# Weight panels of two half sums for fours of groups, a low part split one group later, and compression weights issued from SyncE

## The chip, the core and the metric

One core of a Trainium2 chip runs one program. The metric is the device time of one execution in microseconds (us), median of three runs. Engines are named as the profile names them: PE (TensorE matmuls), PEld (its weight loads), DVE (VectorE), ACT (ScalarE), POOL (GpSimd) and SP (SyncE, which only issues DMAs here).

## What is computed

A stack of six layers on 256 tokens of width 1024, preceded by 16 meta tokens (272 columns in all), in float32: an attention layer (called A0 in the kernel), an mLSTM layer (B), an HGRN2 layer (C), a second attention layer (A1), and then two "second" layers (S0, S1), each with three branches of attention, a merge of the branches and a gated per-layer embedding. Cut to the parts that the change touches:

```python
def mlstm_branch(u, w_in, ...):                       # layer B; w_in is 1024 x 8208
    q, k, v, ig, fg, og, z = _split(u @ w_in, B_SIZES)  # 1024, 1024, 2048, 8, 8, 2048, 2048 columns
    qk = silu(causal_conv(concatenate([q, k]), conv_w, conv_b))
    ...
def compress(kv, pe, w1, w2):                         # layers S0, S1; w1 is 32 x 64 x 128, for k and for v
    hid = gelu(einsum('bnlgd,ldf->bngf', blocks, w1))
...
    up = einsum('bsnw,nwd->bsnd', branches, w_up[i])
    x = x + sum(gates * up, axis=2) @ w_out[i]        # end of layers S0, S1
    x = x + (p[i] @ w_ple[i]) * sigmoid(rmsnorm_2(x, ple_norm_g[i]) @ w_ple_gate[i])
```

## The kernel before

**Groups and panels.** Every projection is cut into groups: 128 output columns for all tokens, summed in one PSUM bank over 8 chunks of 128 input rows. A chunk takes three matmuls, high weights by high tokens, high by low and low by high (`product`, L983), since a float32 number is kept as a rounded high part and a low part; a group is 24 matmuls. Weights come in panels of 1024 rows by 256 columns, 1 MB, which serve two groups (`column_panels`, L373). The raw panel lands in one of two raw buffers (`NSLOT`), ACT writes its high part (L1392) into one of two high buffers, in two halves of four chunks, and DVE subtracts to get the low part (L1824), in the same halves.

**What sets the order.** Each engine runs its own program in order; semaphores alone tie them. SP issues the panels' DMAs in the order of the panels (`load`, L897), each as soon as the low part of the panel two before is cut, so that its raw buffer is free. The program of every engine goes from group to group through `Turns`: at a group's turn an engine first does the later stages of the groups before it (lag 5 down to lag 1) and then the group's own (lag 0). When a group opens a panel, ACT and DVE cut the next panel at that turn (`opened`); the first half of the high part waits until PE has used the first half of the panel two before (`half_used`), the second until that panel is done (`projected`). PE may start a group when the panel's low halves are cut, the tokens' low parts are there and the bank is empty (`proj.take`, four banks in turn).

**The mLSTM layer.** After the 16 gate columns (one panel of 136 columns) come 16 groups of q and k, called the conv part below: DVE evicts each (L1838, lag 0), ACT applies the first tap (L1458, lag 1), DVE the other three (L1912, lag 2). Then 16 groups of v, the value part: DVE evicts, PE turns the block by three transposes (L1039, lag 1), ACT copies (L1426). Then og and z, two groups each per head.

**The end of S0 and S1.** Three times eight `up` groups (4 chunks, 12 matmuls), the third time (b = 2) with the sum of the branches: DVE gates the group (L1994) and adds (L1999), ACT rounds the sum (L1502) and DVE makes its low part (`split_lo`, L2139), the last at lag 1, so ahead of the next group's own stage. Eight `out` groups read these parts, then eight `ple_gate` groups with `ple` groups between them.

**The compression weights** (two DMAs of 1 MB, rows of 512 bytes into 64 partitions) are issued by ACT at the start of `second_layer` (L1766).

## Time and profile before

| | |
|---|---|
| median of 3 runs (lowest, highest) | 1626.11 us (1623.82, 1628.59) |
| profiled execution: own time, span | 1625.37 us, 1622.6 us |
| busy in the span | PE 1528.5 us (94%), DVE 1164.0 (72%), ACT 871.0 (54%), POOL 281.2 (17%) |
| mean DMA rate over the span | 128 GB/s |
| chain that ended last, by engine | PE 63%, DVE 21%, ACT 7%, issue 3%, DMA 3% |

The shares of busy time are an average over stages. A busy PE may still run slowly: PEclk is the share of its full clock (2.4 GHz) that it was granted, and a stretch at 0.5 is one at 1.2 GHz. The chain follows the last instruction back, step by step, to whatever released it.

### The profile page before, as it was taken

How to read it: one execution, taken by the hardware profiler on the slowest of the kernel's cores; microseconds unless marked ns; L12 is line 12 of the kernel's file. 1: busy time of each engine (PE TensorE's matmuls, PEld its weight loads, DVE VectorE, ACT ScalarE, POOL GpSimd, SP SyncE). 2: the span in 40 equal slices, each digit the busy share in tenths (PEclk: the TensorE clock that was granted, in tenths of full speed). 3: DMA queues.
4: the chain of work that ended last, by engine and by line, in shares of the span. 5: the costliest groups of instructions: out<-in, count | busy, mean ns of one | idle time of the engine just before them, and what ended most of it. 6: DMA issues, size and time to landing. Idle time of an engine off the chain costs nothing.

```text
span 1622.6 us, 29485 instructions
## 1 busy us (share of the span) xinstructions
PE 1528.5 (94%) x11936; PEld 1423.7 (88%) x11936; DVE 1164.0 (72%) x2067; ACT 871.0 (54%) x1737; POOL 281.2 (17%) x269
## 2 busy tenths in 40 slices
PE   7999889999999998989899999999898999999986
PEld 6978889888999988789788989899898989999986
DVE  6796784577767887356966788776876689876874
ACT  5765564455647433455754346666454345676453
POOL 2122120122203023011222210122012111112011
PEclk9999989999999999999999999999999999999998
DMA  7422456443355522154239455434548464433531
GB/s 205 130 79 69 126 153 151 113 104 108 117 169 156 157 79 70 35 123 137 79 92 198 111 134 157 126 117 135 172 156 166 131 149 138 141 120 117 202 130 52
DMA packets 258224, 207.07 MB, mean 128 GB/s; under 512 B 76862, under 2 KB 250769, under 8 KB 257962
## 3 DMA queue, kind: packets, MB, share of 16 engines
q1 hardware_dynamic: 249322, 200.80, 43.8%
q10 hardware_dynamic: 8768, 4.40, 1.7%
q8 instruction: 94, 1.54, 0.4%
q14 instruction: 40, 0.33, 0.1%
HBM read 204.14 MB, written 1.05 MB: 126 GB/s over the span
## 4 chain that ended last, share of the span: by engine, by line
PE 63%; DVE 21%; ACT 7%; issue 3%; DMA 3%; SPq 1%; POOL 1%; ACTq 0%; POOLq 0%; DVEq 0%
PE psum L948 61%; DVE weights_lo L1824 8%; ACT weights_hi L1392 3%; DMA weights<-in_b_w_in 2%; PE psum L1104 2%; DVE neg_max L2160 1%; DVE arena L1994 1%; SPq L902 1%; DVE arena L1878 1%; ACT normed_hi L1493 1%; DVE residual L1961 1%; DVE squares L2156 1%; DVE arena L1999 1%; ACT squares L1491 1%; DVE arena L1838 1%
## 5 line engine op out<-in xcount | busy, mean ns | idle before, releaser
L948 PE MATMUL psum<-normed_hi,weights_hi 128*128 128x272 f32 (+1 forms) x2000 | 598.4, 299 | 16.7 <-DVE weights_lo L1824 12.8
L948 PE MATMUL psum<-normed_hi,weights_lo 128*128 128x272 f32 (+1 forms) x2000 | 576.3, 288 | 0.0
L948 PE MATMUL psum<-normed_lo,weights_hi 128*128 128x272 f32 (+1 forms) x2000 | 575.7, 288 | 0.0
L1824 DVE TENSOR_TENSOR weights_lo<-weights,weights_hi 128x1024 fp32r<-128x1024 f32 (+1 forms) x374 | 460.6, 1272 | 81.8 <-ACT weights_hi L1392 81.2
L1392 ACT CAST weights_hi<-weights 128x1024 fp32r<-128x1024 f32 (+1 forms) x374 | 373.6, 1039 | 132.2 <-PE psum L948 66.3
L948 PEld LDWEIGHTS psum<-normed_hi,weights_hi 128*128 128x128 f32 x2000 | 384.1, 192 | 32.8 <-issue 25.8
L948 PEld LDWEIGHTS psum<-normed_lo,weights_hi 128*128 128x128 f32 x2000 | 383.9, 192 | 1.6
L948 PEld LDWEIGHTS psum<-normed_hi,weights_lo 128*128 128x128 f32 x2000 | 384.0, 192 | 0.0
L948 PE MATMUL psum<-arena_rounded,weights_hi 128*128 128x256 f32 (+1 forms) x1536 | 291.7, 291 | 14.8 <-DVE arena L1994 8.4
L948 PEld LDWEIGHTS psum<-arena_rounded,weights_hi 128*128 128x128 f32 x1536 | 244.2, 193 | 19.7 <-DVE arena L1994 8.8
L948 PE MATMUL psum<-arena 128*64 128x128 f32 (+13 forms) x1976 | 243.7, 305 | 12.2 <-DVE arena L2397 10.9
L948 PEld LDWEIGHTS psum<-arena 128*128 128x128 f32 (+7 forms) x1976 | 177.5, 168 | 62.4 <-issue 21.4
L948 PE MATMUL psum<-arena_rounded,weights_lo 128*128 128x256 f32 (+1 forms) x768 | 220.2, 287 | 0.0
L948 PEld LDWEIGHTS psum<-arena_rounded,weights_lo 128*128 128x128 f32 x768 | 148.0, 193 | 0.0
L2611 POOL TENSOR_TENSOR squares<-squares 128x256 f32<-128x256 f32 (+1 forms) x63 | 49.0, 777 | 367.5 <-ACT squares L1491 367.4
L1838 DVE TENSOR_TENSOR arena<-psum,rstd 128x256 f32<-128x256 f32 (+1 forms) x136 | 57.5, 427 | 58.0 <-PE psum L948 53.6
L2652 POOL TENSOR_TENSOR squares<-squares,den 128x1024 f32<-128x1024 f32 (+4 forms) x40 | 52.9, 1323 | 211.4 <-DVE den L2187 76.7
L948 PE MATMUL psum<-weights_hi,normed_hi 128*128 128x256 f32 (+1 forms) x272 | 79.8, 293 | 0.0
L1580 ACT ACTIVATE squares<-squares,neg_max 128x256 f32<-128x256 f32 (+3 forms) x160 | 69.7, 437 | 16.9 <-DVE exp_sink L2169 10.9
L948 PE MATMUL psum<-weights_lo,normed_hi 128*128 128x256 f32 (+1 forms) x272 | 76.2, 280 | 0.0
L948 PE MATMUL psum<-weights_hi,normed_lo 128*128 128x256 f32 (+1 forms) x272 | 76.1, 280 | 0.0
L1491 ACT ACTIVATE squares<-residual 128x256 f32<-128x256 f32 (+1 forms) x72 | 30.6, 425 | 82.0 <-DVE residual L1961 70.1
(272 smaller groups left out, 1811.9 us busy)
## 6 DMA issues: line engine op xcount, KB each, us to landing
weights<-in_w_in SPq DMA_DIRECT2D x56, 1024.0 KB, 5.4
weights<-in_b_w_in SPq DMA_DIRECT2D x32, 1024.0 KB, 8.8
weights<-in_c_w_in SPq DMA_DIRECT2D x16, 1024.0 KB, 5.6
weights<-in_a_w_in SPq DMA_DIRECT2D x12, 1024.0 KB, 5.1
weights<-in_w_up SPq DMA_DIRECT2D x12, 1024.0 KB, 5.0
weights<-in_w_in SPq DMA_DIRECT2D x34, 256.0 KB, 4.6
weights<-in_a_w_in SPq DMA_DIRECT2D x32, 256.0 KB, 4.6
weights<-in_a_w_out SPq DMA_DIRECT2D x8, 1024.0 KB, 5.1
```

The lines of the kernel that those rows point to most:

```text
L902: do.dma_start(dst, src).then_inc(*weights_in[t % NSLOT].mark("panel", t, k))
L948: return do.matmul(out, lhsT, rhs, start=start, stop=stop, skip_group_check=True)
L1104: ins = do.transpose(turn_ps[0:kn, j * nb + kb, 0:rows], S[:, j, k0:k0 + kn], C("ident")[0:rows, 0:rows])
L1392: do.copy(hi(p)[:, c, :], raw(p)[:, c, :]).then_inc(*hi_cut.mark(t, x))
L1491: do.activation(sq[:, g.m, g.t0:g.t0 + g.n], x, ACT.Square).then_inc(*squared.mark(g.key))
L1493: do.activation(halves_at(g)[0], x, ACT.Copy, scale=g.gain[:, g.m:g.m + 1]) \
L1580: ins = do.activation(S[:, j, :], S[:, j, :], ACT.Exp, bias=nm[:, j:j + 1], accum_out=den[:, j:j + 1])
L1824: do.tensor_tensor(lo(p)[:, c, :], raw(p)[:, c, :], hi(p)[:, c, :].bitcast(F32), ALU.subtract) \
L1838: do.tensor_tensor(dst, proj.of(g.key)[g.rows, 0:g.n], rstd[g.rows, 0:g.n], ALU.mult) \
L1878: do.scalar_tensor_tensor(g.dst, g.dst, 1.0, gate_tmp.of(g.key)[:, 0:g.n], ALU.add, ALU.mult) \
L2611: do.tensor_tensor(sq[:, 0, at], sq[:, 0, at], sq[:, g.m, at], ALU.add).then_inc(*square_sums.mark(g.key))
L2652: ins = do.tensor_tensor(S, S, den.unsqueeze(2).broadcast_to([rows, n, K]), ALU.mult)
```

## The change

Three parts.

1. The weights of the mLSTM's conv and value parts come in panels of 512 rows by 512 columns, still 1 MB (`split_panels`). Two of them, part 0 (chunks 0 to 3) and part 1 (chunks 4 to 7), serve four groups. At the first group's turn PE takes four banks and sums chunks 0 to 3 of all four groups (48 matmuls), then chunks 4 to 7 of the first; at the turns of the other three only their chunks 4 to 7 follow (12 matmuls each). The first group's turn cuts part 1, the second group's turn cuts part 0 of the next four (`opens`). The high buffer of part 0 is free after its 48 matmuls, that of part 1 at the end of the four.
2. In the third round of `up` groups the low part of a group is made after the next group has been evicted and added, instead of before; the last one's at the turn of the first `out` group.
3. The compression weights are issued by SP among the panels: for S0 behind the last `out` panel of A1 and behind the first panel of S0, for S1 behind the second and the third `ple_gate` panel of S0, the first of them after a wait for the last `out` group of S0 (whose buffers they overwrite).

```diff
@@ -165,6 +165,7 @@
         self.layer, self.name, self.m, self.kind, self.src = layer, name, m, kind, src
         self.dst, self.arg, self.n, self.t0, self.cols, self.turned = dst, arg, n, t0, cols, turned
         self.rows, self.chunks, self.x0, self.on, self.gain = rows, chunks, x0, on, gain
+        self.parts, self.four = None, None
         self.pair, self.ahead = None, ()
         self.panel, self.opens, self.by_chunks, self.split_ahead = None, False, False, False
 
@@ -172,7 +173,7 @@
 class Panel:
     def __init__(self, at, chunks, cols, moves):
         self.at, self.chunks, self.cols, self.moves = at, chunks, cols, moves
-        self.end = None
+        self.end, self.part = None, None
 
 
 LAGS = (5, 4, 3, 2, 1)
@@ -382,6 +383,21 @@
                 at = c0 + x // per * width
                 src = W[:, at:at + width].rearrange("(c p) n -> p c n", p=P)
                 add_panel(chunks, width, lambda raw, s=src: [(raw, s)], own)
+
+        def split_panels(W, c0, groups):
+
+            for x in range(0, len(groups), 4):
+                own = groups[x:x + 4]
+                at = c0 + x * P
+                halves_ = []
+                for part in range(2):
+                    src = W[part * 4 * P:(part + 1) * 4 * P, at:at + 4 * P].rearrange("(c p) n -> p c n", p=P)
+                    p = add_panel(4, 4 * P, lambda raw, s=src: [(raw, s)], [])
+                    p.part, p.end = part, own[-1].key
+                    halves_.append(p)
+                for y, g in enumerate(own):
+                    g.cols, g.parts, g.four = slice(y * P, y * P + P), halves_, own
+                    g.panel, g.opens = halves_[min(y, 1)], y < 2
 
         def apart_panels(W, c0, groups):
             for x in range(0, len(groups), 4):
@@ -590,8 +606,8 @@
                     [o_lo[:, c, :] for c in range(x * DC, x * DC + DC)])
             lay.out = [out_groups(lay, f"out{x}", ("o", name, x), 0, N1, then if x else None, gain) for x in range(2)]
             column_panels(W, 4096, lay.gates, width=136)
-            column_panels(W, 0, lay.lin_groups)
-            column_panels(W, 2048, lay.v_groups)
+            split_panels(W, 0, lay.lin_groups)
+            split_panels(W, 2048, lay.v_groups)
             for h in range(8):
                 column_panels(W, 4112 + 256 * h, lay.og_groups[2 * h:2 * h + 2])
                 column_panels(W, 6160 + 256 * h, lay.z_groups[2 * h:2 * h + 2])
@@ -886,6 +902,12 @@
 
             return slice(0, p.chunks // 2), slice(p.chunks // 2, p.chunks)
 
+        def used_up(p, first):
+
+            if p.part == 0 or first and p.part is None:
+                return half_used, p.at
+            return projected, p.end
+
         def arrival(p):
 
             return weights_in[p.at % NSLOT], "panel", p.at, len(p.moves(raw(p))) - 1
@@ -909,6 +931,16 @@
                 sp.wait_ge(dve_step, lay.name, "oa")
                 do.dma_start(lay.w_ple, io["w_ple_2"][lay.i].rearrange("(c p) n -> p c n", p=P)) \
                     .then_inc(*w_ple_in.mark(lay.name))
+
+            def compression(lay, kv):
+
+                if lay is S0:
+                    sp.wait_ge(attended, "A1", len(A1.units) - 1)
+                else:
+                    sp.wait_ge(added, S0.out[7].key)
+                do.dma_start(lay.cmp_w1[lay.half[kv]],
+                             io["cmp_w1_v_2" if kv else "cmp_w1_k_2"][lay.i].rearrange("l d f -> d l f")) \
+                    .then_inc(*cmp_w1_in.mark(lay.name, kv))
 
             do.dma_start(xin, io["x"].rearrange("o (a p) d -> p (o a) d", p=P)).then_inc(*tokens_in.mark("x"))
             do.dma_start(xmeta[0:META, :], io["meta"]).then_inc(*tokens_in.mark("meta"))
@@ -935,6 +967,11 @@
                     if t == lay.out[0].panel.at:
                         per_layer(lay)
                 load(t)
+                for kv in range(2):
+                    if t == (A1.out[6], S0.i_q[0])[kv].panel.at:
+                        compression(S0, kv)
+                    if t == S0.gates[2 + 2 * kv].panel.at:
+                        compression(S1, kv)
             sp.wait_ge(copied_act, "result", 2)
             sp.wait_ge(copied_dve, "result", 3)
             do.dma_start(io["out"].rearrange("o (a p) d -> p (o a) d", p=P), out_sb).then_inc(*stored.mark("result"))
@@ -948,7 +985,7 @@
                 return do.matmul(out, lhsT, rhs, start=start, stop=stop, skip_group_check=True)
 
             def project(g):
-                bank = None if g.pair or g.by_chunks else proj.take(pe, g.key)
+                bank = None if g.pair or g.by_chunks or g.parts else proj.take(pe, g.key)
                 if g.kind == "start":
                     pe.wait_ge(tokens_in, "meta")
                     do.transpose(bank[:, 0:META], xmeta[0:META, g.m * P:g.m * P + P], C("ident")[0:META, 0:META])
@@ -966,6 +1003,15 @@
                     return
                 if g.by_chunks:
                     return
+                if g.parts:
+                    if g is g.four[0]:
+                        for x in g.four:
+                            bank = proj.take(pe, x.key)
+                            for c in range(4):
+                                product(x, bank, c)
+                    for c in range(4, 8):
+                        product(g, proj.of(g.key), c)
+                    return
                 if g.pair:
                     if g is g.pair[0]:
                         banks = [proj.take(pe, x.key) for x in g.pair]
@@ -981,23 +1027,26 @@
 
             def product(g, bank, c):
 
-                w_hi, w_lo = hi(g.panel), lo(g.panel)
+                p, at, opens = g.panel, c, g.opens
+                if g.parts:
+                    p, at, opens = g.parts[c // 4], c % 4, g is g.four[0]
+                w_hi, w_lo = hi(p), lo(p)
                 width = g.cols.stop - g.cols.start
                 out = bank[:, 0:width] if g.turned else bank[:, 0:g.n]
                 tokens = slice(g.t0 - g.x0, g.t0 - g.x0 + (P if g.turned else g.n))
                 x_hi, x_lo = halves_of(g.src)
-                middle = g.chunks // 2
-                if g.opens and c in (0, middle):
-                    pe.wait_ge(lo_cut, g.panel.at, c // middle)
+                middle = p.chunks // 2
+                if opens and at in (0, middle):
+                    pe.wait_ge(lo_cut, p.at, at // middle)
                 pe.wait_ge(normed_lo, g.src, c)
                 for x, (w, u) in enumerate(((w_hi, x_hi), (w_hi, x_lo), (w_lo, x_hi))):
-                    w, u = w[:, c, g.cols], u[c][:, tokens]
+                    w, u = w[:, at, g.cols], u[c][:, tokens]
                     last = c == g.chunks - 1 and x == 2
                     i = mm(out, u, w, c == 0 and x == 0, last) if g.turned else mm(out, w, u, c == 0 and x == 0, last)
                     if last:
                         i.then_inc(*projected.mark(g.key))
-                    elif g.key == g.panel.end and c == middle - 1 and x == 2:
-                        i.then_inc(*half_used.mark(g.panel.at))
+                    elif g.key == p.end and at == (3 if p.part == 0 else middle - 1) and x == 2 and p.part != 1:
+                        i.then_inc(*half_used.mark(p.at))
 
             def norm_sum(g):
                 bank = work.take(pe, g.arg)
@@ -1385,10 +1434,8 @@
                 act.wait_ge(*arrival(p))
                 for x in which:
                     c = halves(p)[x]
-                    if p.before is not None and x == 0 and c.stop * p.cols <= p.before.chunks // 2 * p.before.cols:
-                        act.wait_ge(half_used, p.before.at)
-                    elif p.before is not None:
-                        act.wait_ge(projected, p.before.end)
+                    if p.before is not None:
+                        act.wait_ge(*used_up(p.before, x == 0 and c.stop * p.cols <= p.before.chunks // 2 * p.before.cols))
                     do.copy(hi(p)[:, c, :], raw(p)[:, c, :]).then_inc(*hi_cut.mark(t, x))
 
             def opened(p):
@@ -1762,10 +1809,6 @@
                     split_hi(("branch", name, b), [lay.branch[b][:, c, :] for c in range(4)], range(4), (1.0, 0.5, 0.25)[b])
 
                 second_steps.update(cubic=cubic, dots=dots, mean=mean, cut=cut)
-                for kv in range(2):
-                    do.dma_start(lay.cmp_w1[lay.half[kv]],
-                                 io["cmp_w1_v_2" if kv else "cmp_w1_k_2"][lay.i].rearrange("l d f -> d l f")) \
-                        .then_inc(*cmp_w1_in.mark(name, kv))
                 for g in lay.lead:
                     turn(g)
                 turn()
@@ -1998,8 +2041,9 @@
                             dve.wait_ge(dve_step, g.key, "up")
                             do.tensor_tensor(y, y, lay.merge[:, 8 + m, :] if b == 0 else g.dst, ALU.add) \
                                 .then_inc(*dve_step.mark(g.key, "y"))
-                    if lag == 1 and b == 2:
-                        split_lo(("y", g.layer), [lay.merge[:, c, :] for c in range(DC)], [m], 0.5)
+                    if b == 2:
+                        ended = [m - 1] if lag == 0 and m else [m] if lag == 1 and m == DC - 1 else []
+                        split_lo(("y", g.layer), [lay.merge[:, c, :] for c in range(DC)], ended, 0.5)
                 if g.layer == "B" and g.name == "z" and g.m % 2:
                     h = g.m // 2
                     hn = B.hn[h % 2]
```

How the order of the instructions changes, at three places (the line numbers of the changed kernel differ from the old ones by the lines that were added).

DVE in the mLSTM layer, conv part, four groups. `weights_lo` is the cut of a panel (L1824, now L1867), `arena<-psum,rstd` an eviction (L1838, now L1881), `arena<-arena,vectors` the taps (L1912, now L1955). Before:

```order
L1824 TENSOR_TENSOR weights_lo<-weights,weights_hi 128x1024 x2
L1838 TENSOR_TENSOR arena<-psum,rstd 128x272
L1912 SCALAR_TENSOR_TENSOR arena<-arena,vectors 128x272 x3
L1838 TENSOR_TENSOR arena<-psum,rstd 128x272
L1912 SCALAR_TENSOR_TENSOR arena<-arena,vectors 128x272 x3
L1824 TENSOR_TENSOR weights_lo<-weights,weights_hi 128x1024 x2
```

Now:

```order
L1867 TENSOR_TENSOR weights_lo<-weights,weights_hi 128x1024 x2
L1881 TENSOR_TENSOR arena<-psum,rstd 128x272
L1955 SCALAR_TENSOR_TENSOR arena<-arena,vectors 128x272 x3
L1867 TENSOR_TENSOR weights_lo<-weights,weights_hi 128x1024 x2
L1881 TENSOR_TENSOR arena<-psum,rstd 128x272
L1955 SCALAR_TENSOR_TENSOR arena<-arena,vectors 128x272 x3
L1881 TENSOR_TENSOR arena<-psum,rstd 128x272
L1955 SCALAR_TENSOR_TENSOR arena<-arena,vectors 128x272 x3
L1881 TENSOR_TENSOR arena<-psum,rstd 128x272
L1955 SCALAR_TENSOR_TENSOR arena<-arena,vectors 128x272 x3
L1867 TENSOR_TENSOR weights_lo<-weights,weights_hi 128x1024 x2
```

The number of cuts is the same, but two of them now stand close together, one eviction apart, and three groups follow without one.

DVE at the end of S0, the first three `up` groups of the third round, behind the cut of their second panel: L1994 and L1999 (now L2037, L2042) evict and add, L2139 (now L2183) is the low part. Before:

```order
L1824 TENSOR_TENSOR weights_lo<-weights,weights_hi 128x1024 x2
L1994 SCALAR_TENSOR_TENSOR arena<-arena,psum 128x256
L1999 TENSOR_TENSOR arena<-arena 128x256
L2139 SCALAR_TENSOR_TENSOR arena_rounded<-arena,arena_rounded 128x256
L1994 SCALAR_TENSOR_TENSOR arena<-arena,psum 128x256
L1999 TENSOR_TENSOR arena<-arena 128x256
L2139 SCALAR_TENSOR_TENSOR arena_rounded<-arena,arena_rounded 128x256
```

Now:

```order
L1867 TENSOR_TENSOR weights_lo<-weights,weights_hi 128x1024 x2
L2037 SCALAR_TENSOR_TENSOR arena<-arena,psum 128x256
L2042 TENSOR_TENSOR arena<-arena 128x256
L2037 SCALAR_TENSOR_TENSOR arena<-arena,psum 128x256
L2042 TENSOR_TENSOR arena<-arena 128x256
L2183 SCALAR_TENSOR_TENSOR arena_rounded<-arena,arena_rounded 128x256
L2037 SCALAR_TENSOR_TENSOR arena<-arena,psum 128x256
```

The first group has no low part behind it any more; from the second on each place holds the low part of the group before, across the cut at the fifth group too, and the last two stand together in front of the next cut.

SP from the end of S0 to S1. Before:

```order
L907 DMA arena<-in_p 128x2x256
L910 DMA arena<-in_w_ple 128x2x1024
L902 DMA weights<-in_w_out 128x8x256 x4
L902 DMA weights<-in_w_ple_gate 128x8x256 x4
L902 DMA weights<-in_w_in 128x8x256 x2
```

Now:

```order
L924 DMA weights<-in_w_out 128x8x256 x4
L924 DMA weights<-in_w_ple_gate 128x8x256 x2
L941 DMA arena<-in_cmp_w_k 64x32x128
L924 DMA weights<-in_w_ple_gate 128x8x256
L941 DMA arena<-in_cmp_w_v 64x32x128
L924 DMA weights<-in_w_ple_gate 128x8x256
L924 DMA weights<-in_w_in 128x8x256 x2
```

The two compression DMAs, which stood in ACT's program, are now in SP's order between the last three `ple_gate` panels, and the panels behind them are issued after them.

## Rows read from the trace of the kernel before

**Rows 1.** The chain in order of time, mLSTM layer: start us, us, what.
```profile
158.78 14.18 DMA weights<-in_b_w_in
...
222.01 12.36 DMA weights<-in_b_w_in
```

**Rows 2.** Windows: stretch, us, busy time of each engine (instructions), PEclk, DMA, GB/s.
```profile
166.20:228.00 61.80, 54.38 (x387) 53.27 (x388) 51.00 (x82) 36.25 (x62) 12.02 (x12) 0.92 0.51 137
228.00:289.10 61.10, 56.64 (x434) 55.66 (x432) 31.67 (x44) 26.98 (x55) 3.93 (x5) 0.94 0.65 152
255.00:281.00 26.00, 26.00 (x212) 25.86 (x211) 12.24 (x15) 10.18 (x23) 0.00 (x0) 1.00 0.68 155
```

**Rows 3.** PE's waits, 166 to 290 us: waiter, releaser, us, times, longest us.
```profile
PE psum L948 <- DVE weights_lo L1824: 8.3, 6, 3.2
PE psum L1039 <- DVE gate_tmp L1838: 4.5, 2, 4.1
```

**Rows 4.** DMA issues of the span: count, KB each, median us from issue to landing.
```profile
weights<-in_b_w_in SPq DMA_DIRECT2D x32, 1024.0 KB, 8.8
...
weights<-in_w_up SPq DMA_DIRECT2D x12, 1024.0 KB, 5.0
...
weights<-in_w_out SPq DMA_DIRECT2D x8, 1024.0 KB, 5.1
...
arena<-in_cmp_w_k ACTq DMA_DIRECT2D x2, 1024.0 KB, 9.5
...
weights<-in_b_w_in SPq DMA_DIRECT2D x1, 544.0 KB, 7.0
```

**Rows 5.** DMA issues, two single mLSTM panels, issued at 176.4 and 365.6 us.
```profile
weights<-in_b_w_in SPq DMA_DIRECT2D x1, 1024.0 KB, 7.7
weights<-in_b_w_in SPq DMA_DIRECT2D x1, 1024.0 KB, 11.3
```

**Rows 6.** Groups of DVE, 166 to 228 us: count, busy us, mean ns, idle before.
```profile
L1824 DVE TENSOR_TENSOR weights_lo<-weights,weights_hi 128x1024 fp32r<-128x1024 f32 x18 | 24.1, 1377 | 11.1 <-ACT weights_hi L1392 11.1
L1912 DVE SCALAR_TENSOR_TENSOR arena<-arena,vectors 128x272 f32<-128x272 f32 x39 | 20.1, 516 | 0.9
L1838 DVE TENSOR_TENSOR arena<-psum,rstd 128x272 f32<-128x272 f32 x14 | 6.1, 435 | 0.2
```

**Rows 7.** Timeline of DVE, end of S0: start us, us, instruction, idle before and releaser.
```profile
1163.80 0.43 DVE L2139 SCALAR_TENSOR_TENSOR arena_rounded<-arena,arena_rounded 128x256 fp32r<-128x256 f32 x1 [0.49 <-ACT arena_rounded L1502]
1164.74 2.36 DVE L1824 TENSOR_TENSOR weights_lo<-weights,weights_hi 128x1024 fp32r<-128x1024 f32 x2 [0.51 <-ACT weights_hi L1392]
...
1168.72 0.41 DVE L1994 SCALAR_TENSOR_TENSOR arena<-arena,psum 128x256 f32<-128x256 f32 x1
...
1174.42 2.36 DVE L1824 TENSOR_TENSOR weights_lo<-weights,weights_hi 128x1024 fp32r<-128x1024 f32 x2 [0.52 <-ACT weights_hi L1392]
```

**Rows 8.** PE's waits of the whole span, two that come once per S layer.
```profile
PE psum L948 <- DVE arena L1994: 8.4, 2, 4.2
...
PE psum L948 <- ACT arena L1448: 5.6, 2, 3.2
```

**Rows 9.** Timeline of ACT, start of S0.
```profile
851.22 2.65 ACTq L1766 DMA_DIRECT2D arena<-in_cmp_w_v  x1
853.96 1.99 ACT L1392 CAST weights_hi<-weights 128x1024 fp32r<-128x1024 f32 x2 [2.62 <-issue]
```

**Rows 10.** Windows: PE's clock after that wait.
```profile
857.00:862.00 5.00, 4.91 (x27) 4.86 (x28) 1.92 (x5) 1.26 (x3) 1.44 (x2) 0.66 1.23 194
```

**Rows 11.** Timeline of ACT, start of S1.
```profile
1231.36 1.74 ACTq L1766 DMA_DIRECT2D arena<-in_cmp_w_v  x1
```

**Rows 12.** Timeline of SP, DVE and ACT, `ple_gate` panels of S0.
```profile
1195.87 0.37 SPq L902 DMA_DIRECT2D weights<-in_w_ple_gate  x1
...
1197.65 0.41 DVE L1961 TENSOR_TENSOR residual<-psum,residual 128x256 f32<-128x256 f32 x1
...
1205.16 1.99 ACT L1392 CAST weights_hi<-weights 128x1024 fp32r<-128x1024 f32 x2
```

## The prediction

> **What bounds the kernel now.** I read the page's summary first: PE is busy 94% of the span, so a change can only win where PE waits or runs at its lower clock. Then the chain that ended last: in the mLSTM layer it runs through DMAs of `b_w_in` panels, three of them, the first with 14.2 us and the last with 12.4 [rows 1]. The windows give the stage its size [rows 2]: 166.2 to 289.1 us, 122.9 us for the conv and value parts, with 387 + 434 = 821 matmuls. Undisturbed, PE needs 26.0 / 212 = 0.1226 us for one [rows 2], 100.7 us for all, so 22 us are lost: 12.8 in PE's two waits [rows 3], for low parts whose panel came late and for evictions that stand behind them on DVE, and most of the rest in clock, granted 0.92 and 0.94 on average [rows 2]. If the lost clock is time at 1.2 GHz, 8% and 6% lost are 16% and 12% of the time spent there, 9.9 and 7.3 us, which cost half of that, 8.6 us. The DMA issues say why panels are late: 8.8 us median, where panels of `w_up` and `w_out`, also 1 MB, land in 5.0 and 5.1 [rows 4]. Last I read DVE, ACT and SP where the other two parts touch them [rows 6, 7, 9, 11, 12].
>
> **Part 1, fours of groups.** The work stays: 32 half cuts of the 16 panels (order of DVE), the same matmuls. What changes is the rows of a panel (1024 of 1 KB become 512 of 2 KB), the pattern of the cuts, and the slack.
>
> What does a panel take? One that flew alone took 7.7 us [rows 5]. The gates panel has the same 1024 rows and about half the bytes, and took 7.0 [rows 4]: the time hardly went with bytes. Row length alone is not it either, since `w_out` has rows of 1 KB and takes 5.1 [rows 4]; rows of this one matrix are dear. The lower bound after the change is `w_up`, of the new shape, 5.0 [rows 4], the upper bound 7.7, as now. Since the gates panel says that the excess goes with rows, I take half of the excess, 5.0 + 2.7 / 2 = 6.3 us.
>
> Then what sets the pace? For a four, DVE has 4 cuts, 4 evictions and 12 taps: 4 x 1.377 + 4 x 0.435 + 12 x 0.516 = 13.4 us [rows 6]; with about 0.6 us idle at the start of a four, where it waits for 12 matmuls of the second half, 14.0. PE needs 96 x 0.1226 = 11.8. So the conv part is paced by DVE, 4 x 14.0 = 56 us. The value part has no taps and is paced by PE: 4 x (96 + 12 transposes) x 0.1226 = 53 us. At the crossing the last taps still fill DVE, and PE waits for an eviction before it can transpose; that wait was 4.1 us at its longest [rows 3], I take 3. From 166.2 that ends at 278.2, 10.9 us earlier. Two panels take 12.6 us of transfer in a four of 13 to 14, so they stay hidden. DVE-bound, PE is busy 84% of the conv part; I allow 3.4 us at 1.2 GHz, 1.7 lost. **Gain 9.2 us.** ACT's two cuts (1.99 us for a pair of halves [rows 9]) and DVE's (two at 1.377) come to 4.8 us; PE spends 48 x 0.1226 = 5.9 on the first halves meanwhile, so the high buffer that part 1 gets only at the end of a four is covered, by 1.1 us. Bounds: DVE without idle, no crossing and no clock loss, 166.2 + 53.6 + 53, gains 16; transfers at 7.7 in series, 16 x 7.7 = 123.2, gain nothing; landings as long as today's, rival 2.
>
> **Part 2, the low part one group later.** In the timeline of DVE at the end of S0 each group holds DVE for 0.48 to 0.49 us until ACT has rounded the sum [rows 7]. With the low part behind the next eviction and add (0.41 and some 0.4 us) the rounding is hidden. Ahead of the fourth group's sum three such waits and one low part (0.4, since one fewer stands there) go: 1.9 us, by which ACT's next high part and the cut at 1164.74 come earlier. That cut then waits some 1.0 us for ACT in place of 0.51 + 0.49; this is counted. PE waits for the eviction at 1168.72 [rows 7], 4.2 us [rows 8]; one more 0.48 goes before it, so PE starts `out` 2.4 us earlier. Three waits go before the eighth group's sum, so the second cut (1174.42) comes 1.9 + 3 x 0.48 = 3.3 us earlier. The first two `out` panels are 9.7 us apart there [rows 7], with 48 matmuls of one panel in 5.9 us, so the cut and not PE paces them: 3.3 us for each S layer. **Gain 6.6 us**; at least 2 x 2.4 = 4.8, if PE is late with the banks; at most 9, if a clock fall that follows the 4.2 us wait goes too.
>
> **Part 3, compression weights.** At the start of S0 ACT spends 2.65 us on issuing a DMA, and the cut behind it waits 2.62 [rows 9]. PE's longest wait for a ROPE operand (L1448) is 3.2 there [rows 8], and the granted clock is 0.66 from 857 to 862 [rows 10]: 3.4 us at 1.2 GHz, 1.7 lost. Without the issue the wait falls to 0.6 to 0.9 and the fall may not happen: 2.3 of the wait and 1.5 of the 1.7, **3.8 us** (1.8 to 4.3). SP, which now issues it, stands early there; its panels behind it share the DMAs with 2 MB and have about 1 us to spare.
>
> At the start of S1 the issue costs ACT 1.74 us [rows 11], and PE's other wait of that kind is 5.6 - 3.2 = 2.4 [rows 8]; it goes, +1.7. But SP must now wait for the last `out` group of S0, added at 1197.65 + 0.41, before the first compression DMA, and the `ple_gate` panel that it issued at 1195.87 stands behind [rows 12]. That panel goes out at about 1198.6 with 1 MB ahead of it: 5.0 us for it [rows 4] and something between 3 and 5 for sharing (two together took 9.5 [rows 4]), so it lands at 1206.7 to 1208.1, while ACT cut it at 1205.16 [rows 12]. 1.5 to 2.9 us late, PE has about 0.5 of slack: -2.2. **Net -0.5** (+3.4 if the panel is not delayed; -4 if it lands 9.5 after the issue behind a slower one and the clock falls).
>
> **Sum.** 9.2 + 6.6 + 3.8 - 0.5 = 19.1 us. The profiled execution took 1625.4, which gives 1606.3; it stands 0.7 below the median, so the forecast is 1607.0.
>
> **Rivals.**
> 1. *The rows are no dearer than the bytes.* The panels keep 7.7 us each, and 16 of them in series fill 123 us: DMA paces the stage, part 1 gives 0, the sum is 9.9, 1616.2. For it: it is what a panel of this matrix costs now, alone [rows 5], and panels that overlap take longer [rows 1]. Against it: the gates panel [rows 4]. It decides above 7.0 us per panel (112 / 16). Chance 0.25. The Trainium skill, page "DMA: Bandwidth & Descriptors", section "Latency and other measured facts", tells of transfers that slow down by the row pitch in HBM when it is near a large power of two, and that a small padding did not help; here the pitch is 32,832 bytes, 64 over 32 KiB, and no part of the change touches it. By that rule the landing stays and this rival holds. The pitches it lists begin far above, and `w_out`, whose pitch is a power of two too (4 KiB), lands in 5.1, so I don't make it the forecast.
> 2. *Bursts make the panels late: slower.* The four wants its two panels within 3 us of each other and then none for 10; issued close together, they share the DMAs. Panels that the chain runs through took 12.4 and 14.2 [rows 1], another 11.3 [rows 5]. If a panel costs 8.8 us in series, the median of [rows 4], the stage takes 16 x 8.8 = 140.8, 17.9 longer, against 9.9 gained elsewhere: 1634.8. It makes the kernel slower from 8.3 us on ((122.9 + 9.9) / 16). Against it: nothing suggests that longer rows cost more, and 7.7 was seen alone. Chance 0.10.
> 3. *The SP wait of S1 costs more*: `ple_gate` starved by two compression DMAs, 5 us lost in place of 0.5 with the rest as forecast: 1611.5. Chance 0.10.
>
> **How the numbers follow.** Forecast 0.55, the rivals as given. The likeliest case's own range is 1598 to 1615: part 1 may give 7 more, or some 6 less before rival 1 begins, and the other parts together 2 either way. The range is 1597 to 1621: it takes in rivals 1 and 3 and leaves out rival 2 and the ends. A measurement of this kernel can tell a difference of about 0.3%, 4.9 us, from none. Faster by more: the forecast and rival 3 (0.65), and rival 1 in six of seven cases (0.21), some of it lost to small mishaps, 0.82. Within: 0.09. Slower: rival 2 less its mild cases, 0.09.
>
> **What would show it.** Right: `b_w_in` in 1 MB panels lands 5 to 7 us after issue in the value part; PE's waits for low parts and evictions in the conv and value parts sum to under 5 us; the stage ends near 278; DVE shows no idle of 0.49 before a low part in the third round of `up`, and PE's wait for the eviction (L1994) is under 2 us in each S layer; PE's wait for L1448 is under 1 at S0. Wrong: landings near 8 or more in pairs (rivals 1 and 2), with PE waiting for low parts at the start of each four; or a `ple_gate` cut in S0 that waits over 3 us for its DMA (rival 3).

## The result, and the profile after

| | before | the change |
|---|---|---|
| median (lowest, highest) | 1625.59 us (1623.82, 1628.59), 4 runs | 1614.13 us (1610.03, 1616.20), 4 runs |
| profiled execution: own time, span | 1625.37, 1622.6 us | 1616.20, 1613.7 us |

The medians differ by 11.5 us. The ratio is 0.9924 (95% interval 0.9909 to 0.9940), which is 12.4 us of the time before. The forecast was 1607.0, 19.1 us faster, with a range of 1597 to 1621. The profiled execution of the change is the slowest of its four, 2 us above their median.

To see where the time went I take one event that occurs equally often in both programs, the 374 cuts of low parts on DVE, and compare the start of the k-th cut in the two timelines. What is left of the offset from one point to the next belongs to the stage between. The columns are the stages, with the time of their end in the kernel before; the numbers are us gained (-) or lost (+) in the profiled execution against that of the kernel before (the kernels e1 to e11 are told below).

| kernel | start to 145 | mLSTM conv, value, to 292 | rest, to 547 | HGRN2, to 665 | A1, to 840 | start of S0, to 930 | to 1150 | end of S0, to 1181 | S0 to S1, to 1304 | to 1524 | end of S1 | sum |
|---|---|---|---|---|---|---|---|---|---|---|---|---|
| the change | 1.6 | -8.8 | 0.0 | 3.7 | -0.5 | -0.1 | 0.0 | -3.8 | 3.4 | 0.0 | -4.4 | -8.9 |
| e1 (part 1) | 0.7 | -8.3 | -0.1 | 4.6 | -0.6 | 1.7 | 0.0 | 0.0 | -1.8 | 0.0 | -0.1 | -3.8 |
| e2 (part 2) | -0.1 | -0.2 | -0.1 | 0.0 | -0.2 | 0.3 | 0.0 | -3.8 | 0.2 | 0.0 | -4.5 | -8.3 |
| e3 (parts 1, 2) | -0.6 | -9.1 | -0.1 | 1.6 | -0.1 | 0.3 | 0.0 | -3.8 | 0.0 | 0.0 | -4.4 | -16.1 |
| e4 | 0.8 | -8.9 | 0.0 | 0.0 | -0.2 | 6.5 | 0.0 | -3.8 | 6.7 | 0.0 | -3.9 | -2.8 |
| e5 | 0.3 | -5.2 | 0.0 | 1.6 | -0.1 | 0.0 | 0.0 | -3.8 | 0.2 | 0.0 | -4.4 | -11.3 |
| e6 | -0.4 | -8.6 | 0.0 | 1.6 | 1.0 | -0.1 | 0.0 | -3.8 | 0.1 | 0.0 | -4.4 | -14.6 |
| e7 | 1.7 | -8.8 | 0.0 | 3.7 | -0.5 | -0.8 | 0.1 | -3.8 | -3.3 | 0.0 | -4.7 | -16.3 |
| e8 (e1 again) | 0.9 | -7.4 | -0.1 | 1.6 | -0.2 | 0.4 | 0.0 | 0.5 | 0.0 | 0.0 | -0.1 | -4.3 |
| e9 | 0.4 | -8.9 | -0.1 | 2.3 | 0.9 | 6.9 | 0.0 | -3.8 | -3.3 | 0.0 | -4.4 | -10.0 |
| e10 | 0.2 | -8.7 | 0.0 | 4.7 | -0.6 | -4.2 | 0.0 | -3.8 | -3.2 | 0.0 | -4.8 | -20.4 |
| e11 (e7 again) | 0.6 | -8.8 | 0.0 | 4.7 | 1.0 | -2.0 | 0.0 | -3.8 | -3.2 | 0.0 | -4.3 | -15.8 |

So parts 1 and 2 stand in their own stages with 8.8 and 8.2 us, near the forecast 9.2 and 6.6. Part 3, forecast to gain 3.3, lost 3.3. And 3.7 us went in the HGRN2 layer, which the change does not touch.

One trace is one execution. In e1, which has nothing of part 3, the start of S0 lost 1.7 us and the stretch from S0 to S1 gained 1.8, and e8, the same program, shows 0.4 and 0.0 there. A single number of these stages is therefore good to about 2 us. The mLSTM stage (7.4 to 9.1 in the executions with part 1 and rows of 2 KB) and the end of S0 (3.8 in every execution with part 2) repeat better.

**The mLSTM stage.** The windows of [rows 2], now (same columns):

```profile
166.20:228.00 61.80, 56.54 (x429) 54.17 (x428) 53.19 (x87) 39.03 (x65) 15.88 (x13) 1.00 0.72 157
228.00:289.10 61.10, 57.64 (x449) 55.46 (x448) 32.90 (x48) 28.81 (x61) 4.01 (x3) 1.00 0.70 144
```

and PE's waits of [rows 3], 160 to 300 us:

```profile
PE psum L985 <- DVE weights_lo L1867: 5.7, 8, 0.9
PE psum L1088 <- DVE gate_tmp L1881: 1.8, 2, 1.4
PE psum L985 <- DVE arena L1881: 0.9, 3, 0.5
PE psum L1094 <- DVE arena L1979: 0.3, 1, 0.3
```

The granted clock rose from 0.92 and 0.94 to 1.00, and the waits fell from 12.8 to 8.7 us. No wait is longer than 1.4, where 3.2 and 4.1 stood. Eight short ones for low parts are left, two at the start of each four from the second to the fifth. The groups of DVE, 166 to 228 us, say why [rows 6 show them before]:

```profile
L1955 DVE SCALAR_TENSOR_TENSOR arena<-arena,vectors 128x272 f32<-128x272 f32 x42 | 23.0, 547 | 1.0
L1867 DVE TENSOR_TENSOR weights_lo<-weights,weights_hi 128x1024 fp32r<-128x1024 f32 x18 | 22.6, 1295 | 3.2 <-ACT weights_hi L1439 3.2
L1881 DVE TENSOR_TENSOR arena<-psum,rstd 128x272 f32<-128x272 f32 x16 | 7.0, 439 | 4.9 <-PE psum L985 4.7
```

DVE was idle 11.1 us before cuts (late panels, through ACT), now 3.2. New are 4.9 before evictions: at the start of a four DVE has cut and waits for the 12 matmuls of the second half, 1.2 us each time. The conv part is paced by DVE, as forecast.

**The end of S0.** DVE's timeline, to be held against [rows 7]; the change is 4.1 us ahead here, so 1164.74 before answers to 1160.6.

```profile
1156.70 0.42 DVE L2042 TENSOR_TENSOR arena<-arena 128x256 f32<-128x256 f32 x1
1157.04 0.42 DVE L2183 SCALAR_TENSOR_TENSOR arena_rounded<-arena,arena_rounded 128x256 fp32r<-128x256 f32 x1
1158.55 2.36 DVE L1867 TENSOR_TENSOR weights_lo<-weights,weights_hi 128x1024 fp32r<-128x1024 f32 x2 [1.09 <-ACT weights_hi L1439]
...
1166.49 2.36 DVE L1867 TENSOR_TENSOR weights_lo<-weights,weights_hi 128x1024 fp32r<-128x1024 f32 x2 [0.51 <-ACT weights_hi L1439]
```

No low part waits any more; the first cut waits 1.09 us for ACT (forecast 1.0) and starts 2.1 us earlier (forecast 1.9), the second 1174.42 - 4.13 - 1166.49 = 3.8 earlier (forecast 3.3). Five of PE's waits of the whole span:

```profile
PE psum L985 <- DVE arena L1881: 6.0, 4, 5.1
PE psum L985 <- ACT head_tmp L1488: 4.4, 3, 1.7
PE psum L1424 <- DVE squares L2629: 4.4, 1, 4.4
PE psum L985 <- ACT arena L1495: 3.4, 2, 2.7
PE psum L985 <- DVE arena L2037: 3.3, 2, 1.7
```

The wait of [rows 8] for the eviction fell from 4.2 to 1.7 in each S layer. But the first row is new (0.2 us in all before): 5.1 us for an eviction.

**Where part 3 lost.** That wait stands at the end of S0. SP's timeline there, ACT's cut of the third `ple_gate` panel, PE's row, and the window behind it:

```profile
1190.12 0.61 SPq L941 DMA_DIRECT2D arena<-in_cmp_w_k  x1
1190.78 1.99 SPq L924 DMA_DIRECT2D weights<-in_w_ple_gate  x1
1192.81 2.71 SPq L941 DMA_DIRECT2D arena<-in_cmp_w_v  x1
1195.56 6.83 SPq L924 DMA_DIRECT2D weights<-in_w_ple_gate  x1
```

```profile
1203.06 1.99 ACT L1439 CAST weights_hi<-weights 128x1024 fp32r<-128x1024 f32 x2 [5.78 <-DMA weights<-in_w_ple_gate]
...
1206.88 0.79 PE L985 MATMUL psum<-arena_rounded,weights_hi 128*128 128x256 f32 x2 [5.08 <-DVE arena L1881]
```

```profile
1204.00:1211.00 7.00, 4.12 (x19) 4.12 (x20) 5.19 (x9) 3.38 (x8) 0.93 (x2) 0.53 1.14 246
```

The DMA issues from 1190 to 1196 (count, KB each, us from issue to landing), where `ple_gate` panels took 5.0 before, and then the third panel alone, the one issued at 1190.78:

```profile
weights<-in_w_ple_gate SPq DMA_DIRECT2D x2, 1024.0 KB, 14.3
arena<-in_cmp_w_k SPq DMA_DIRECT2D x1, 1024.0 KB, 9.0
arena<-in_cmp_w_v SPq DMA_DIRECT2D x1, 1024.0 KB, 16.2
...
weights<-in_w_ple_gate SPq DMA_DIRECT2D x1, 1024.0 KB, 12.3
```

Four 1 MB transfers were in flight together, and the issues themselves took SP longer: 2.0, 2.7 and 6.8 us where 0.37 stood [rows 12]. ACT waited 5.8 us for the third panel, PE 5.1 us for what stands on DVE behind the late cut, and the granted clock from 1204 to 1211 us was 0.53, so nearly all of 7 us at 1.2 GHz (PE was idle until 1206.9). At the start of S0 it is the same on a smaller scale. DMA issues from 831 to 840 (`w_in` median 5.4 elsewhere), PE's waits from 820 to 925, and the window behind them:

```profile
weights<-in_w_in SPq DMA_DIRECT2D x2, 1024.0 KB, 10.8
arena<-in_cmp_w_v SPq DMA_DIRECT2D x1, 1024.0 KB, 14.9
```

```profile
PE psum L985 <- ACT arena L1495: 2.7, 1, 2.7
PE psum L985 <- DVE weights_lo L1867: 1.6, 2, 1.0
```

```profile
853.00:858.00 5.00, 5.00 (x27) 4.82 (x28) 4.05 (x7) 2.18 (x3) 1.43 (x2) 0.67 0.53 84
```

ACT no longer issues, but the panels come so late that the same wait is 2.7 us (3.2 before [rows 8]) and the clock still falls, 0.67 against 0.66 [rows 10].

### The profile page after: what moved, and what is told of

It is laid out like the page before. It is cut to its first block, busy times and chain, and to the rows that moved or that the text cites. A ratio compares the mean times of both kernels' runs of the same rounds, so it can differ in the third digit from the quotient of the medians.

```text
span 1613.7 us, 29478 instructions
## 1 busy us (share of the span) xinstructions
PE 1528.6 (95%) x11936; PEld 1421.6 (88%) x11936; DVE 1159.8 (72%) x2067; ACT 869.2 (54%) x1737; POOL 281.7 (17%) x269
## 4 chain that ended last, share of the span: by engine, by line
PE 67%; DVE 20%; ACT 6%; issue 3%; DMA 2%; SPq 2%; POOL 1%; POOLq 0%; DVEq 0%; ACTq 0%
PE psum L985 64%; DVE weights_lo L1867 8%; PE psum L1153 3%; ACT weights_hi L1439 2%; DVE arena L1955 1%; SPq L924 1%; DMA weights<-in_w_ple_gate 1%; DVE arena L2037 1%; DVE neg_max L2204 1%; DVE arena L1881 1%; DMA weights<-in_w_in 1%; DVE arena_rounded L2183 1%; DVE squares L2200 1%; DVE arena L2441 1%; DVE arena L2042 1%
## 5 line engine op out<-in xcount | busy, mean ns | idle before, releaser
L985 PE MATMUL psum<-normed_hi,weights_hi 128*128 128x272 f32 (+1 forms) x2000 | 596.9, 298 | 13.7 <-DVE weights_lo L1867 9.6
L1867 DVE TENSOR_TENSOR weights_lo<-weights,weights_hi 128x1024 fp32r<-128x1024 f32 (+1 forms) x374 | 459.4, 1268 | 65.5 <-ACT weights_hi L1439 64.8
L985 PE MATMUL psum<-arena 128*64 128x128 f32 (+13 forms) x1976 | 247.1, 308 | 12.4 <-DVE arena L2441 11.3
L985 PEld LDWEIGHTS psum<-arena 128*128 128x128 f32 (+7 forms) x1976 | 181.0, 171 | 62.7 <-issue 21.6
L1881 DVE TENSOR_TENSOR arena<-psum,rstd 128x256 f32<-128x256 f32 (+1 forms) x136 | 57.4, 426 | 62.9 <-PE psum L985 59.3
```

The source lines that it names most:

```text
L985: return do.matmul(out, lhsT, rhs, start=start, stop=stop, skip_group_check=True)
L1867: do.tensor_tensor(lo(p)[:, c, :], raw(p)[:, c, :], hi(p)[:, c, :].bitcast(F32), ALU.subtract) \
L1881: do.tensor_tensor(dst, proj.of(g.key)[g.rows, 0:g.n], rstd[g.rows, 0:g.n], ALU.mult) \
```

## The experiments

**e1, e2, e3: the parts alone.** e1 is the kernel before with part 1, e2 with part 2, e3 with both; the compression weights are issued by ACT as before. The runs take the other hunks of the diff back. What part 1 changes in the calls, and what part 2 changes:

```diff
-            column_panels(W, 0, lay.lin_groups)
-            column_panels(W, 2048, lay.v_groups)
+            split_panels(W, 0, lay.lin_groups)
+            split_panels(W, 2048, lay.v_groups)
```

```diff
-                    if lag == 1 and b == 2:
-                        split_lo(("y", g.layer), [lay.merge[:, c, :] for c in range(DC)], [m], 0.5)
+                    if b == 2:
+                        ended = [m - 1] if lag == 0 and m else [m] if lag == 1 and m == DC - 1 else []
+                        split_lo(("y", g.layer), [lay.merge[:, c, :] for c in range(DC)], ended, 0.5)
```

> Part 1 alone. Theory (the traces of before and after, the same cut compared in both): the conv and value parts end 8.8 us earlier and nothing behind them is touched, so 1625.6 - 8.8 = 1617, and in the trace the offset reached at 289 us stays to the end within 2 us. Rival: the HGRN2 layer, where the trace of after lost 3.7 us, loses it because of the fours; then 1625.6 - 8.8 + 3.7 = 1620.5 and the loss stands between 565 and 665 us again.

Measured: 1620.32 us (1616.64 to 1625.30, 12 runs), ratio 0.9964 (0.9950 to 0.9978). The stage gained 8.3 in the trace, and the HGRN2 layer lost 4.6. The median looks like the rival (1620.5); e8 tells more.

> Part 2 alone. Theory: the third round of up groups and the out groups end 3.8 us earlier in S0 and 4.4 in S1, as in the trace of after, 1625.6 - 8.2 = 1617.4; at least 3.3 for each layer by the prediction (1619.0). Rival: the two layers gain only the 2.4 us by which PE starts, and give the rest back in the ple_gate groups, 1620.8.

Measured: 1617.24 us, ratio 0.9946 (0.9928 to 0.9964), 3.8 and 4.5 us at the two places and at most 0.3 elsewhere. The theory holds.

> Parts 1 and 2, compression weights on ACT as before. Theory: in the trace of after the compression weights gained 0.6 us at the start of S0 and lost 3.5 us around the start of S1, so without that part the kernel is 2.9 us faster than the change: 1613.2 - 2.9 = 1610.3, by the sum of parts 1 and 2 alone 1625.6 - 17 = 1608.6. Rival: the loss at the start of S1 comes from part 2 (the earlier end of S0 moves the first panels of S1), then it stays: 1613 or more.

Measured: 1610.65 us, ratio 0.9903 (0.9886 to 0.9919). Without part 3 the median is 3.5 us below that of the change, near the 3 us that the traces gave. The two intervals touch (0.9909 to 0.9940 for the change), so the times alone don't settle it. In the trace the stretch from S0 to S1 loses nothing (0.0 for 3.4), so the rival falls.

**e4: the compression weights 30 us later.**

```diff
-                for kv in range(2):
-                    if t == (A1.out[6], S0.i_q[0])[kv].panel.at:
-                        compression(S0, kv)
-                    if t == S0.gates[2 + 2 * kv].panel.at:
-                        compression(S1, kv)
+                for lay in (S0, S1):
+                    for kv in range(2):
+                        if t == lay.a_q[2 * kv].panel.at:
+                            compression(lay, kv)
```

> Parts 1 and 2, and the compression weights issued by SP behind the first and the third... a_q panel of the same layer (the first and the second 1 MB panel of a_q, about 30 us before their first use), in place of behind ple_gate and A1. Theory: what part 3 lost were panels late behind 2 MB in the queue where PE had no slack; behind a_q each panel has about 3 us, so ACT's issue time is gained (3.8 at S0, 1.7 at S1) and nothing lost: 1608.6 - 5.5 = 1603. Rival: 2 MB cost the panels behind them their time wherever they stand (5 us a MB, less the slack): PE waits 2 to 4 us in each layer at a_q, 1608 to 1612.

Measured: 1618.68 us (1614.86 to 1625.17), ratio 0.9964 (0.9949 to 0.9979). A miss, worse than the rival. At 871 us e4 was 7.4 us further ahead than at 840, with neither ACT's issue nor 2 MB among the panels there. Of these, 3.1 us are a lead of DVE's cuts alone: e10 is 7.3 ahead at the same cut and 4.2 at 906 us, with no wait of PE and no lower clock in between. So the start of S0 gave e4 some 4.3, and it then lost 10.8. The panels behind the 2 MB landed 9.4, 12.3 and 8.1 us after their issue, DVE, which waits for their cuts in its order, ended the last of the token windows that the 64 compression matmuls read (L2494) at 886.7, and PE began 0.1 us later:

```profile
885.24 1.50 DVE L2494 TENSOR_TENSOR arena<-arena,vectors 64x120 f32<-64x120 f32 x4
886.84 13.24 PE L984 MATMUL psum<-arena 128*128 128x60 f32 x64 [2.00 <-issue]
```

The profile names no releaser for this wait. That it was DVE is read from the two times; the second MB of compression weights, the other thing that these matmuls need, had landed at 878.9.

```profile
890.00:895.00 5.00, 5.00 (x26) 5.00 (x25) 0.00 (x0) 0.00 (x0) 0.00 (x0) 0.50 0.05 11
...
900.00:905.00 5.00, 5.00 (x26) 5.00 (x26) 4.03 (x12) 0.46 (x2) 0.00 (x0) 0.54 0.00 0
```

In e3 the same 64 matmuls took 7.25 us, without a wait ahead:

```profile
890.00:895.00 5.00, 5.00 (x47) 5.00 (x47) 0.04 (x1) 0.77 (x1) 0.00 (x0) 1.00 0.24 60
```

So a wait of 2.0 us was followed by some 17 us at 1.2 GHz, through all of these matmuls and on to 904 us, when PE was back in matmuls of 256 columns. Half of the 17 us (8.5, an estimate) and PE's waits (2.0, and 0.3 just before) make the 10.8. In S1 the 64 matmuls stood behind a wait of 1.9 us, and the granted clock from 1275 to 1285 us was 0.50.

**e5, e6: is it the rows?** Both are e3 with two DMAs for a panel. e5 takes 256 columns each (rows of 1 KB), e6 two chunks each (rows of 2 KB):

```diff
-                    p = add_panel(4, 4 * P, lambda raw, s=src: [(raw, s)], [])
+                    p = add_panel(4, 4 * P, lambda raw, s=src: [(raw[:, :, x * 256:x * 256 + 256], s[:, :, x * 256:x * 256 + 256]) for x in range(2)], [])
```

```diff
-                    p = add_panel(4, 4 * P, lambda raw, s=src: [(raw, s)], [])
+                    p = add_panel(4, 4 * P, lambda raw, s=src: [(raw[:, x * 2:x * 2 + 2, :], s[:, x * 2:x * 2 + 2, :]) for x in range(2)], [])
```

> Parts 1 and 2 (as e3, 1610.7), but each panel of 512 rows by 512 columns is loaded by two DMAs of 256 columns: 1024 rows of 1 KB, as in the panels before, at the same places and times. Theory of the prediction (the excess of this matrix goes with rows): a panel is in after 7.5 to 10 us in place of 6 and 8, the stage loses the 8.8 us that part 1 gained, and PE waits for low parts again: about 1619. Rival 1 of the prediction (rows are no dearer than bytes, the gain was in the order of the fours): landings and time stay, 1611.

> The control of the run before: also two DMAs for each panel, but of two chunks each, so rows stay 2 KB. Both theories: as e3, 1610 to 1612; if it is slower too, the second DMA issue is what costs and the run before says nothing of rows.

Measured: e5 1615.24 us, ratio 0.9927 (0.9909 to 0.9944); e6 1611.94, 0.9910 (0.9894 to 0.9927). The control is within 1.3 us of e3. With short rows the stage gained 5.2 in place of 8.6, and DVE's idle before cuts (166 to 228 us) was 6.2 in e5 for 2.5 in e6:

```profile
L1856 DVE TENSOR_TENSOR weights_lo<-weights,weights_hi 128x1024 fp32r<-128x1024 f32 x18 | 23.6, 1350 | 6.2 <-ACT weights_hi L1424 6.2
...
L1856 DVE TENSOR_TENSOR weights_lo<-weights,weights_hi 128x1024 fp32r<-128x1024 f32 x17 | 21.5, 1301 | 2.5 <-ACT weights_hi L1424 2.5
```

Each theory had a part of it: by the traces some 3.4 us of part 1 come from longer rows, and 5.2 from what is left of it, the order of the fours and the smaller steps in which their panels are used (which of these, no run tells). The 5.2 lies outside the 7.4 to 9.1 of the executions with rows of 2 KB; the intervals of the two times overlap. The landings of one panel's two halves (median of the two), e5 and then e6, of a panel issued first in its four (182 and 178.3 us), say how much the rows are worth:

```profile
weights<-in_b_w_in SPq DMA_DIRECT2D x2, 512.0 KB, 7.9
```

```profile
weights<-in_b_w_in SPq DMA_DIRECT2D x2, 512.0 KB, 6.6
```

The later half, for which the cut waits, landed 9.4 us after its issue in e5 and 7.6 in e6; in the next four it was 6.3 and 5.7.

**e7, e9, e10: other places for the compression weights**, all with parts 1 and 2 and issued by SP. In S0: e7 has one ahead of and one behind the last `out` panel of A1, e9 both behind the pieces of the i_k and b_k panel, e10 one ahead of that `out` panel and the other behind the first a_q panel. In S1 all three have both behind i_k and b_k. e10:

```diff
+                if t == A1.out[6].panel.at:
+                    compression(S0, 0)
                 load(t)
-                for kv in range(2):
-                    if t == (A1.out[6], S0.i_q[0])[kv].panel.at:
-                        compression(S0, kv)
-                    if t == S0.gates[2 + 2 * kv].panel.at:
+                if t == S1.b_k[0].panel.at:
+                    for kv in range(2):
                         compression(S1, kv)
+                if t == S0.a_q[0].panel.at:
+                    compression(S0, 1)
```

> Parts 1 and 2; the compression weights issued by SP, for S0 one before and one behind the last out panel of A1 (one panel earlier than in the change), for S1 behind the four pieces of the i_k and b_k panel, so about when ACT issued them. Theory: what part 3 lost were panels behind the 2 MB where PE has no slack. In S0 DMA is idle when the first goes out, the i_q panels keep their time, and the start of S0 gains what e4 showed there before its own loss, up to 7 us; in S1 1.7 for ACT's issue: 1602 to 1605. Rival: the 2 MB delay the i_q panels and the small panels in S0 again, as in the change (gain 0.6), and in S1 what lay behind ACT's issue is the DMAs' load and not the issue: 1609 to 1612.

Measured: 1607.45 us (1602.48 to 1609.58), ratio 0.9876 (0.9856 to 0.9896), between the two. In S1 3.3 us gained; in S0 0.8, since the first i_q panel landed 11.4 us after its issue and PE waited 2.7 for its low part. The theory holds in S1, the rival in S0.

> Parts 1 and 2; the compression weights issued by SP in both layers behind the four pieces of the i_k and b_k panel, as e7 has it in S1 only, so about 3 us before ACT issued them, and not among panels of A1 or S0's i_q. Theory: ACT's issue time is what is gained, and no panel with less slack stands behind the 2 MB; e7 gained 3.3 us at this place in S1 over e3, so twice 3.3, 1610.7 - 6.6 = 1604. Rival: S0 differs (its small panels follow closer), the DMAs are the bound there as in the kernel before, and it gains nothing: 1607.4 as e7.

Measured: 1614.14 us, ratio 0.9929 (0.9916 to 0.9943). A miss: S0 lost 6.9 us at the place where S1 gained 3.3. A wait and what followed it:

```profile
865.83 1.19 PE L984 MATMUL psum<-arena,const 128*128 128x256 f32 x2 [3.12 <-ACT arena L1494]
```

```profile
865.00:875.00 10.00, 9.17 (x39) 8.83 (x40) 6.11 (x11) 4.46 (x8) 3.16 (x3) 0.51 0.85 192
875.00:882.00 7.00, 7.00 (x34) 7.00 (x35) 2.67 (x3) 3.40 (x4) 0.00 (x0) 0.50 0.38 131
```

The trace shows one difference: the next panel was issued 2.8 us behind the second MB in S0 and landed after 12.6 us, and 6.3 us behind it in S1, landing after 9.5. Whether that is why S1 bears the same place was not tried.

> As e7, but S0's second MB of compression weights goes behind the first a_q panel, 31 us later, so that no two MB go out together. Theory: in e7 the first MB (issued while the DMAs were idle) delayed PE by 0.8 us, the second by 2.9 behind the first i_q panel; behind a_q one MB alone leaves the panels within their slack of 3 us, so S0's start gains 4 to 7 us over e3 and not 1: 1601 to 1604. Rival: one MB behind a_q makes PE wait at the compression matmuls as in e4 (2.0 us and a clock at half for 17 us after): 1612 or more.

Measured: 1604.83 us (1603.99 to 1605.61, 4 runs), ratio 0.9877 (0.9864 to 0.9890), the fastest kernel by its median and 0.8 us above what the theory said. S0's start gains 4.2, 4.5 over e3, and PE does not wait at the compression matmuls, so the rival falls. e7 beside it on the same chip (e11):

> e7 once more beside it, on the same chip: 1606 to 1609, between e10 and e3 by the theory.

Measured: 1608.51 us, ratio 0.9895 (0.9878 to 0.9913). The intervals of e7, e10 and e11 overlap, so e10's lead over e7 is not settled by the times; in the traces S0's start gains 4.2 in e10, 0.8 and 2.0 in e7 and e11. The same wait for the low part of the first panel, 2.7 and 2.9 us, was followed by a lower clock in e7 (0.66 from 845 to 850 us) and by none in e11 (1.00 from 847 to 852). Two of PE's waits there (820 to 925 us), e10:

```profile
PE psum L987 <- DVE weights_lo L1869: 1.2, 2, 0.6
PE psum L987 <- ACT arena L1497: 0.6, 1, 0.6
```

**e8: the HGRN2 layer.**

> Part 1 alone once more, one look. The times of e1 fall into two groups (1616.6 to 1617.4, and 1619.5 to 1625.3). Theory: the 4.6 us that its profiled execution lost in the HGRN2 layer are falls of TensorE's clock that come in some executions and not in others; a second profile shows other falls, and loses 0 to 5 us there. Rival: they belong to the changed program, then the same stretches (570 to 600 and 606 to 645 us) lose the same again.

Measured: 1620.91 us, one run. Two windows of e1 and then of e8, the same program:

```profile
580.00:600.00 20.00, 18.20 (x164) 17.67 (x163) 17.00 (x27) 6.80 (x8) 4.42 (x2) 0.91 0.31 100
...
620.00:640.00 20.00, 17.21 (x131) 16.63 (x130) 13.07 (x19) 8.59 (x12) 11.90 (x11) 0.91 0.17 54
```

```profile
580.00:600.00 20.00, 18.20 (x164) 17.66 (x162) 17.01 (x27) 6.80 (x8) 4.86 (x2) 0.91 0.29 93
...
620.00:640.00 20.00, 17.05 (x143) 16.16 (x141) 15.72 (x21) 10.13 (x14) 11.34 (x11) 1.00 0.17 54
```

The fall at 580 to 600 us came in both, and in the kernel before too (0.91). At 620 to 640 us one program fell to a lower clock in one execution and not in the other, and the layer lost 4.6 and 1.6 us. So a fall does not belong to the program alone. The clock is what the layer loses: granted over 547 to 665 us it was 0.99 in the kernel before, e2 and e4 (nothing lost), 0.97 in e3, e5, e6, e8 and e9 (1.6 to 2.3 lost), 0.96 in the change and e7 (3.7), 0.94 in e1, e10 and e11 (4.6 and 4.7). What stays open: of the eleven profiled executions with the fours in the table ten lost 1.6 to 4.7 us there and one (e4) none, and e2 without them none. The times point the same way: e1's median gained 5.0 us, though its stage gained 8.3 and 7.4 in the two traces. Whether an earlier arrival makes falls likelier can't be said from these.

## Why the prediction was right or wrong

- **The time.** It lies in the range and 7.1 us above the forecast. Parts 1 and 2 gave 17.0 in their stages where 15.8 was summed; part 3 lost 3.3 where 3.3 was to be gained. That the time is still in the range is partly luck: the width was there for rival 1, which did not come. The likeliest case's own range (1598 to 1615), which let parts 2 and 3 together vary by 2, holds it only at its end; in the trace they came out 5.0 short of their 9.9.
- **Part 1, right in its sum (9.2; 7.4 to 9.1 measured), half right in its reason.** The conv part is paced by DVE, 14.3 to 14.5 us a four from the second on for 14.0, with 1.2 us idle at the start of a four and not 0.6; no clock was lost where 1.7 was allowed. The step "the excess goes with rows, 6.3 us" failed as a price: panels land after about 6 or about 8 us (last section), and rows of half the length cost 3.4 us of the stage, so the larger part of the gain is not the rows. With the fours two cuts stand close together and then three groups without one, and DVE idles less before cuts. Where the gain stands is as summed: at the last eviction of the conv part the change was 4.0 us ahead (the offset at 145 us taken off), at the fourth of the value part 8.9, behind the crossing, and at the sixteenth 8.8; a four of the value part took 13.4 us, summed 13.2.
- **Rival 1 (DMA paces the stage) did not come**, nor rival 2: in this stage PE never waited over 0.9 us at a time for a low part. What rival 2 rested on was for the most part not bursts: the panels of 14.2, 12.4 and 11.3 us [rows 1, 5] all hold the second quarter of 4 KB of a row, and the 11.3 was in flight alone but for its first 1.0 us (last section). The 7.7 that the prediction took for any panel alone is a fourth quarter, the quickest of the four in the conv part. By its own terms rival 2 adds up to 1634.1 and not 1634.8.
- **Part 2, right** by place and mechanism, and 0.5 to 1.1 us a layer larger than summed.
- **Part 3, S0: the step that failed is "its panels behind it share the DMAs with 2 MB and have about 1 us to spare".** The panels came 4 to 5 us later, more than they had to spare, so the wait of 3.2 us fell only to 2.7, the clock fell again, and the gain was 0.1. In e10, where no panel of that place is late, this wait is 0.6 and no clock is lost, and the start gains 4.2: the 3.8 of the sum. No run moves ACT's issue alone, so how much of it was the issue, and how much the two transfers beside it, stays open.
- **Part 3, S1: the loss was sized -2.2, and by difference was about -6.7.** The `ple_gate` panel landed 12.3 us after its issue, not 8.1 to 9.5, since the second compression DMA and the next panel joined it, and the clock fell behind the wait, which the sum had not priced. The 9.5 was taken for "two together", but it is the first of a pair; the second of each pair took longer before as well:

```profile
arena<-in_cmp_w_v ACTq DMA_DIRECT2D x2, 1024.0 KB, 14.9
```

The -2.2 of S1 is also the middle of 1.5 to 2.9 without the 0.5 of slack that the same sentence names. ACT's issue was worth 3.3 (e7), not 1.7: the wait went from 2.4 to 0.7 us as summed, and with it a stretch at a lower clock (0.66 in the 5 us behind the wait before, 1.00 in e7) that the sum did not count. Together 3.4 lost, near rival 3 (5 with a chance of 0.10), whose sign came too: the cut waited 5.8 us for its DMA.

- **The signs.** Two of those for "right" came, no idle before a low part in the third round of `up` and 1.7 us for the eviction. PE's waits in the conv and value parts (8.7, not under 5) and for the operand at S0 (2.7, not under 1) did not, the stage ended 8.8 earlier and not 11, and half of the panels landed near 8 us, with short waits at the start of fours.
- **Not foreseen:** the 3.7 us of the HGRN2 layer. Parts 1 to 3 in the trace make -13.7; with this and small things -8.9 in the profiled execution, and 11.5 by the medians.

## What to carry to other kernels

A transfer moved off an engine's program still has to go somewhere: look, panel by panel, at what it is put in front of and how long those can wait, because here two transfers of 1 MB among the panels made those behind them land after 12.3 and 16.3 us in place of 5. Price a wait by what runs behind it: here the clock that fell behind a wait of 2 to 5 us cost an estimated 2 to 3 us more in the change, and 8 to 9 in e4 and e9 (half of the time at 1.2 GHz, from the windows above). And compare stages by one event that both programs hold equally often; it showed three gains and two losses that the 12 us had hidden.
